# Layer 1 of a two-layer encoder: the memory's turns moved among the key/value products, turns of two blocks, and weight splits at other places

## The chip, the cores and the metric

One Trainium2 chip, all 8 cores. Five cores share the prompt of 512 tokens and three the sample of 256, so that each core answers for its own 128 rows of the output. The metric is device microseconds (us) of the slowest core. Before the change three runs took 1069.23 to 1070.13, median 1069.63.

## The reference, cut to what matters

```
for l in range(2):
    x = x + token_mixer(rms_norm(x, g_mix[l]), w_in[l], ..., w_out[l], cos, sin)
    x = x + cross_attention(rms_norm(x, g_cross[l]), mem, g_mem[l], w_cq[l], w_ckv[l], w_co[l])
    x = x + conv_ffn(rms_norm(x, g_ffn[l]), w_gu[l], ..., w_down[l])
return rms_norm(x, g_final)
```

The width is 1024. The token mixer projects to queries, keys and values, runs a banded attention of 8 heads of 64 (called A below) and three dilated ones mixed by their sums of exponentials, of 8 heads (B0 and B1, four heads each), normalises the two halves of the heads (oa and ob) and multiplies by w_out. The cross attention (X, 4 heads of 128) takes keys and values from 256 rows of normalised memory. The FFN has 2816 hidden columns, a convolution over three tokens on its gate, and an exact GELU.

## The kernel before, in words

**Work and its order.** Layer 0 is computed whole on each core, in 4 tiles of 128 tokens. Layer 1 needs keys and values of all tokens but everything else only for the core's own 128 rows. Two functions write out the order by hand as lists of items (first_layer, line 231, and second_layer, line 330); weave (156) and interleave (316) spread one list through another. Every engine walks the same list and does its own part of each item, so an item's place in the list is its place in the queue of each engine that takes part in it. Layer 1 goes: key/value products in five chunks of 16 (qkv_items, 174; chunk[0] to chunk[4], in the order A, B0 keys, B0 values, B1 keys, B1 values, lines 333 to 334); the own rows' queries (q1, rawq, prepq); the attention in steps of two units (paired_steps, 102: score, softmax, turn of the probabilities, exp, values, then take, normalise and a turn of the heads); the memory's values (memv) and keys (memk) for the cross attention, which fill those steps and the time after them; the output product (outa and outb, lin_items, 196); the cross query (q1 2); the cross steps (131); the FFN.

**Products.** Each float32 operand is held as a high and a low half, and a product is three matmuls: high by high, high by low, low by high (acts_first, 1118; the matmul is recorded as line 1103 or 1104). A float32 matmul, as the turns and the warm-up use it, has two records in the trace.

**Weights.** There are 216 tiles of 128x1024 float32 (512 KB). SyncE's queue (SP, lines 1027 to 1060) issues their loads in order, at line 1056, each once its landing slot is free. A landed tile is split by two items called part: the high half is a cast (line 853, ScalarE in layer 1), the low half a subtraction (line 850; VectorE, or GpSimd for the memory's and the last key/value weights: split_engines, 512). Landing slots are a ring of 4 (W_IN), and from layer 1's B0 values on four more in the place of the residual x (ring, 484; grow_in, 565). The last weights of layer 1, w_down, are used unsplit and land in six whole slots (whole_at, 816). Split tiles lie in 4 slots, and in 5 more once the last attention values are done. Plan (536) puts a tile's part items behind the last use of the tile whose split slot it takes; the five that take the new slots come right behind the values of B1 (lines 575 to 600), which is ahead of the take of those heads in the list.

**Turns.** A turn is a group of TensorE transposes into one of two PSUM banks (t_bank, 809; line 1197). ScalarE copies out the high half (lines 1499 and 1501), VectorE the low half (1706 and 1708). TensorE waits before a turn for the low half of the turn two before it (do, 1183). A turn of layer 1 has four blocks of 128, that of the cross heads (ox) two (turns, 209). A reader of the turned blocks waits by turned_done (1166).

**The memory.** memory_turned (223) loads 2 tiles of 128 rows, squares them, takes rstd (1602: some ten small VectorE operations), scales and turns them, four turns. In layer 1 the loads stand at the start of chunk 1, squares to scaling in chunk 2, and the turns in the attention's steps 4 to 6. The turned memory lies in XT, the place of the turned x (memt, 742).

**Others.** WARM (524) names items ahead of which TensorE does matmuls on the identity that nobody reads (keep_warm, 1169; line 1181). take copies the last heads out of PSUM on ScalarE (1531). normalise (1790 and on, VectorE) divides the heads, add (1807 and 1809, VectorE) adds a product to the residual. GpSimd adds the two parts of a rope (1067 and 1068), and at every rstd item waits for its result.

## Time and profile before

| | |
|---|---|
| runs | 1069.23, 1069.63, 1070.13 us |
| the profiled execution | 1070.31 us |
| span of the slowest core (core 6) | 1068.2 us |
| spans of the eight cores | 1063.4 to 1068.2 us |
| TensorE matmul (PE) busy | 1020.5 us, 96% |
| TensorE weight load (PEld) | 867.8 us, 81% |
| VectorE (DVE) | 606.9 us, 57% |
| ScalarE (ACT) | 476.7 us, 45% |
| GpSimd (POOL) | 325.1 us, 30% |
| moved by DMA | 122.09 MB, mean 114 GB/s |

All rows and times in the text are those of the slowest core's profiled execution, counted from the start of its span, unless another core is named. The time of an execution holds a little more than the span (1070.31 against 1068.2). Busy shares are means over the whole span, whereas the change lies in layer 1, which begins at about 720 us.

### The profile page before, as it was taken

To read this page: it belongs to the slowest core of one execution; us is meant where nothing else is said; L and a number is where in the kernel's file an instruction comes from. 1 tells how busy PE (TensorE), PEld (TensorE's weight loads), DVE (VectorE), ACT (ScalarE), POOL (GpSimd) and SP (SyncE) were. 2 spreads that over 40 slices of the span, in tenths; PEclk is the share of its full clock that TensorE was granted. 3 is DMA by queue.
4 is the path that set the end of the run, shared out by engine and by line. 5 is a ranking of instruction groups with operands and counts; after the bars stand their busy time and mean duration, and the time that the engine had idled before them with its cause. 6 is when DMAs were issued, how large, how long until landed. Compare 5 with 4: busy or idle time off the path is not lost. (4 is left out here: it accounts for less than half of the span.)

```text
span 1068.2 us, 16189 instructions; the slowest of 8 cores (1063.4 to 1068.2 us)
## 1 busy us (share of the span) xinstructions
PE 1020.5 (96%) x5972; PEld 867.8 (81%) x5972; DVE 606.9 (57%) x1178; ACT 476.7 (45%) x909; POOL 325.1 (30%) x170
## 2 busy tenths in 40 slices
PE   7999999998999999999999999999999988999997
PEld 7898999878888788888888888888888788877664
DVE  4546656674546667663156531642573667878672
ACT  3246756766455353222122321223454755655541
POOL 0543232113343224534444444443216103000000
PEclk9999999999999999999999999999999999999999
DMA  7421121212332123333323233233355115768981
GB/s 233 139 80 40 41 60 40 80 40 60 99 118 80 40 79 99 97 101 99 98 79 107 92 99 98 99 99 99 115 175 165 40 41 179 234 185 282 328 268 61
DMA packets 33915, 122.09 MB, mean 114 GB/s; under 512 B 3760, under 2 KB 3888, under 8 KB 33712
## 3 DMA queue, kind: packets, MB, share of 16 engines
q1 hardware_dynamic: 31968, 114.83, 34.1%
q10 hardware_dynamic: 1872, 6.24, 2.0%
q8 instruction: 50, 0.82, 0.3%
q14 instruction: 25, 0.20, 0.1%
HBM read 120.53 MB, written 0.52 MB: 113 GB/s over the span
## 5 line engine op out<-in xcount | busy, mean ns | idle before, releaser
L850 POOL TENSOR_TENSOR w_lo<-w_landed_tile,w_hi 128x1024 fp32r<-128x1024 f32 x113 | 273.6, 2424 | 446.9 <-ACT w_hi L853 400.6
L1104 PE MATMUL ps<-w_hi,x_turned 128*128 128x256 f32 (+1 forms) x1152 | 262.7, 312 | 8.5 <-DVE x_turned L1708 5.6
L1104 PE MATMUL ps<-x_turned,w_hi 128*128 128x512 f32 (+1 forms) x784 | 240.5, 388 | 0.3 <-DVE x_turned L1708 0.3
L853 ACT CAST w_hi<-w_landed_tile 128x1024 fp32r<-128x1024 f32 x132 | 138.4, 1049 | 185.6 <-PE ps L1104 180.7
L1104 PEld LDWEIGHTS ps<-w_hi,x_turned 128*128 128x128 f32 x1152 | 193.3, 193 | 18.3 <-issue 10.7
L1104 PE MATMUL ps<-w_lo,x_turned 128*128 128x256 f32 (+1 forms) x576 | 174.8, 304 | 0.0
L1104 PEld LDWEIGHTS ps<-x_turned,w_hi 128*128 128x128 f32 x784 | 145.6, 188 | 30.0 <-DVE x_turned L1708 0.7
L1104 PE MATMUL ps<-w_hi,regions 128*128 128x512 f32 (+1 forms) x532 | 159.5, 378 | 1.0 <-DVE regions L1708 0.7
L1104 PE MATMUL ps<-x_turned,w_lo 128*128 128x512 f32 (+1 forms) x392 | 151.8, 387 | 0.0
L1104 PEld LDWEIGHTS ps<-w_lo,x_turned 128*128 128x128 f32 x576 | 111.4, 193 | 3.1 <-issue 0.2
L1104 PEld LDWEIGHTS ps<-w_hi,regions 128*128 128x128 f32 x532 | 97.9, 188 | 19.3 <-ACT regions L853 0.9
L1104 PE MATMUL ps<-w_lo,regions 128*128 128x512 f32 (+1 forms) x266 | 99.7, 375 | 0.0
L1104 PE MATMUL ps<-regions 128*128 128x512 f32 (+4 forms) x498 | 92.2, 379 | 2.4 <-DVE regions L1795 1.5
L1104 PEld LDWEIGHTS ps<-x_turned,w_lo 128*128 128x128 f32 x392 | 73.6, 188 | 15.0
L1104 PEld LDWEIGHTS ps<-regions 128*128 128x128 f32 (+1 forms) x498 | 62.5, 187 | 18.4 <-issue 6.3
L1809 DVE TENSOR_TENSOR x_residual<-ps,x_residual 128x512 f32<-128x512 f32 x40 | 27.5, 688 | 87.2 <-PE ps L1104 86.9
L1499 ACT CAST probs_turned<-ps 128x512 fp32r<-128x512 f32 (+2 forms) x100 | 45.9, 496 | 53.0 <-PE ps L1197 52.8
L1538 ACT ACTIVATE probs<-probs,minus_maxima 128x512 f32<-128x512 f32 (+2 forms) x100 | 62.6, 632 | 9.4 <-DVE minus_maxima L1762 9.1
L1708 DVE SCALAR_TENSOR_TENSOR x_turned<-ps,eye_gains_sinks_valid,x_turned 128x512 fp32r<-128x512 f32 (+1 forms) x56 | 34.1, 633 | 53.0 <-ACT x_turned L1501 52.8
L1104 PEld LDWEIGHTS ps<-w_lo,regions 128*128 128x128 f32 x266 | 50.1, 188 | 9.0 <-issue 0.2
L1831 DVE SCALAR_TENSOR_TENSOR attention_out<-attention_out,masks_conv_pick 128x511 f32<-128x511 f32 x22 | 51.8, 2354 | 0.8
L1197 PE MATMUL ps<-eye_gains_sinks_valid,probs 128*128 128x128 f32 x320 | 48.4, 280 | 3.8 <-DVE regions L1708 2.6
(167 smaller groups left out, 1391.7 us busy)
## 6 DMA issues: line engine op xcount, KB each, us to landing
w_landed_tile<-weights_dram SPq DMA_DIRECT2D x154, 512.0 KB, 3.6
x_residual<-weights_dram SPq DMA_DIRECT2D x40, 512.0 KB, 6.1
scratch<-weights_dram SPq DMA_DIRECT2D x8, 512.0 KB, 8.3
probs<-weights_dram SPq DMA_DIRECT2D x6, 512.0 KB, 7.7
masks_conv_pick<-weights_dram SPq DMA_DIRECT2D x4, 512.0 KB, 5.7
attention_out<-weights_dram SPq DMA_DIRECT2D x4, 512.0 KB, 9.0
masks_conv_pick<-later_dram ACTq DMA_DIRECT2D x1, 1560.0 KB, 7.6
x_residual<-x_in_dram SPq DMA_DIRECT2D x4, 256.0 KB, 8.8
```

Of the source, the lines that this page charges most:

```text
L850: ins = eng.tensor_tensor(lo, src, hi.bitcast(F32), ALU.subtract)
L853: ins = eng.copy(hi, src) if plan.engines[i][0] == "act" else eng.tensor_copy(hi, src)
L1104: ins = pe.matmul(dst, lhsT, rhs, start=start, stop=stop, skip_group_check=True)
L1197: ins = pe.transpose(PS[:, t_bank(it), i * P:(i + 1) * P], s, EYE[:, :])
L1499: ins = nc.scalar.copy(hi, src)
L1538: nc.scalar.activation(p, p, ACT.Exp, bias=NB[:, col:col + 1], scale=-1.0, accum_out=DEN[:, col:col + 1]).then_inc(exp_done, 1)
L1708: ins = nc.vector.scalar_tensor_tensor(lo, src, gain, hi.bitcast(F32), ALU.mult, ALU.subtract)
L1809: nc.vector.tensor_tensor(x, bank, x, ALU.add).then_inc(added, 1)
L1831: settle([nc.vector.scalar_tensor_tensor(dst[:, 1:end], src[:, 0:end - 1], tap(n, 0), dst[:, 1:end], ALU.mult, ALU.add) for dst, src, n, e ...
```

## The change

**Memory.** In layer 1 the loads come behind the masks in chunk 0, the squares, rstd and scaling in chunk 0's second half and the start of chunk 1, and the four turns among products 4 to 11 of chunk 1. The turned memory gets a place of its own over X. The items pick and rstd of mix move accordingly, and the attention's fill is divided anew.

**Turns.** Those of out, cross and ffn have two blocks each, so there are twice as many, and their readers wait for each pair. The score of a cross head waits only for its own head's keys.

**Splits.** The first tile for the new slots is split behind the take of the last heads (one), their normalisation (three) and the rstd of ob (three); splits that fall due before the last of these are held back until behind it.

**Landing.** The ring is 4, then 6 from layer 1's first tile on, then 9; whole tiles land in X and the scratch. SP's waits for the first use of these places change with them.

**Warm-up.** Three bursts go with the memory's turns (6, 6 and 8), and three get shorter: 5 to 3, 14 to 4, 8 to 2.

```diff
+IN_MORE_L1, IN_MORE_LATE = 2, 3
...
-    return [("turn", l, what, k) for k in range(k0, k1, (2 if what == "ox" else 4) if l else 1)]
+    return [("turn", l, what, k) for k in range(k0, k1, blocks_turned(what) if l else 1)]
+
+def blocks_turned(what):
+    return 4 if what == "mix" else 2
...
-    items += [("rstd", l, "mix_all"), ("masks", l), ("sinks", l)] + flat(chunk[0][8:])
-
     memory = memory_turned(l)
-    items += [("pick", l, 0), ("pick", l, 1)] + flat(memory[:2])
-    items += flat(chunk[1][:8]) + squares(l, "mix") + flat(chunk[1][8:10]) + [("rstd", l, "mix")] + flat(chunk[1][10:])
-    items += turns(l, "mix", 0, KD) + flat(interleave(chunk[2], memory[2:-4]))
+    items += [("rstd", l, "mix_all"), ("masks", l), ("sinks", l)] + flat(memory[:2])
+    items += flat(chunk[0][8:12]) + flat(interleave(chunk[0][12:], memory[2:6]))
+    items += [("pick", l, 0), ("pick", l, 1)] + flat(memory[6:7]) + flat(interleave(chunk[1][:4], memory[7:9]))
+    items += flat(interleave(chunk[1][4:12], memory[9:])) + squares(l, "mix") + flat(chunk[1][12:])
+    items += turns(l, "mix", 0, KD) + flat(chunk[2][:4]) + [("rstd", l, "mix")] + flat(chunk[2][4:])
...
-    items += weave(steps[:4], fill[20:]) + weave(steps[4:5], memory[-4:-3]) + weave(steps[5:6], memory[-3:-1])
-    items += weave(steps[6:7], memory[-1:] + values[:4] + [squares_of(l, "oa"), [("rstd", l, "oa")]])
-    items += weave(steps[7:], values[4:KD] + [turns(l, "out", 0, 4)] + values[KD:] + lin_items(l, "outa", 0) + lin_items(l, "outa", 1))
+    items += weave(steps[:5], fill[20:]) + weave(steps[5:7], values[:KD] + [squares_of(l, "oa"), [("rstd", l, "oa")]])
+    items += weave(steps[7:9], [turns(l, "out", 0, 4)] + values[KD:])
+    items += weave(steps[9:], lin_items(l, "outa", 0) + lin_items(l, "outa", 1))
...
-    items += [("q1", l, 2, k) for k in range(4, KD)] + [("rawq", l, 2)] + flat(keys[12:]) + [("turn", l, "q1", 2)]
+    items += [("q1", l, 2, k) for k in range(4, KD)] + [("rawq", l, 2)] + flat(keys[12:13]) + [("turn", l, "q1", 2)]
+    items += flat(keys[13:])
...
-    ("turn", 1, "qk", "B0", 1, 1): (3, NEXT), ("qkv", 1, "B1", 1, 0, 1): (9, 3), ("turn", 1, "mem", 0, 0): (6, NEXT),
-    ("turn", 1, "mem", 1, 0): (6, NEXT), ("memv", 1, 0, 0): (8, NEXT), ("turn", 1, "probs", "B1", 3): (4, NEXT),
-    ("turn", 1, "heads", "B1", 0): (5, NEXT), ("turn", 1, "out", 4): (14, NEXT), ("score", 1, "X", 0): (8, NEXT),
+    ("turn", 1, "qk", "B0", 1, 1): (3, NEXT), ("qkv", 1, "B1", 1, 0, 1): (9, 3), ("turn", 1, "probs", "B1", 3): (4, NEXT),
+    ("turn", 1, "heads", "B1", 0): (3, NEXT), ("turn", 1, "out", 4): (4, NEXT), ("score", 1, "X", 0): (2, NEXT),
...
+STAGED = (("take", 1, "B1", 0),) + (("normalise", 1, "B1", 0),) * 3 + (("rstd", 1, "ob"),) * 3
...
-        self.grow_in = next(self.tile_index[tile_of(it)] for it in items if it[:4] == ("qkv", 1, "B0", 2)) + IN_SLOTS
+        self.first_l1 = next(self.tile_index[tile_of(it)] for it in items if it[:4] == ("qkv", 1, "A", 2))
+        last_rotated = next(self.tile_index[tile_of(it)] for it in items if it == ("qkv", 1, "B1", 2, KD - 1, 1))
+        late = last_rotated + 1 + IN_SLOTS + IN_MORE_L1
+        self.in_places = places_in_ring(len(self.split_tiles), IN_SLOTS,
+                                        [(self.first_l1, IN_MORE_L1), (late, IN_MORE_LATE)])
...
             if last is None:
-                last = "attention done" if s >= W_SLOTS else "start"
-            elif i >= self.grow_w + W_MORE:
+                last = "start"
+            if 0 <= s - self.grow_w < len(STAGED):
+                last = STAGED[s - self.grow_w]
+            elif i >= self.grow_w + len(STAGED):
...
-                self.items += after.get(told, [])
+                now = after.get(told, [])
+                if now and STAGED[-1] not in done and now[0][2] > self.grow_w:
+                    held += now
+                else:
+                    self.items += now
                 told += 1
-            if it == ("values", 1, "B1", 0):
-                self.items += after["attention done"]
+            if it in STAGED:
+                self.items += after[it]
+            if it == STAGED[-1]:
+                self.items += held
+                held = []
...
+        MEM_TURNED = nc.alloc_sbuf_tensor_at("memory_turned", [P, NT * D], F32R, offset=nc.sbuf_base - 4 * NT * D)
...
-            return parts(XT[:, 0:2 * KD * MEM] if l else R[:, R_B0:R_B0 + 2 * KD * MEM], KD)
+            return parts(MEM_TURNED[:, :] if l else R[:, R_B0:R_B0 + 2 * KD * MEM], KD)
...
-        whole_at = [MASKS[:, 2 * SEQ:2 * SEQ + TILE], SCR[:, 0:TILE], SCR[:, TILE:2 * TILE], AO[:, 3 * TILE:4 * TILE],
-                    PR[:, 0:2, :].rearrange("p a c -> p (a c)"), PR[:, 2:4, :].rearrange("p a c -> p (a c)")]
+        more_landing = [AO[:, 3 * TILE:4 * TILE], MASKS[:, 2 * SEQ:2 * SEQ + TILE]]
+        more_landing += [XT_WHOLE[:, n * TILE:(n + 1) * TILE] for n in (1, 2, 3)]
+        whole_at = [SCR[:, 0:TILE], SCR[:, TILE:2 * TILE]] + [X[:, t, :] for t in range(NT)]
...
                     sp.wait_ge(heads_out, number["values", 1, "B1", 0])
-                    sp.wait_ge(turned, number["turn", 1, "probs", "X", HX - 1])
-                    sp.wait_ge(lo_done, number["turn", 1, "mem", NM - 1, 1])
+                    sp.wait_ge(split_done, max(number["split", 1, "kx", HX - 1], number["split", 1, "vx", 1]))
+                elif IN_SLOTS <= i < plan.first_l1 + IN_MORE_L1:
+
+                    sp.wait_ge(hid_lo, NF)
+                    sp.wait_ge(maxed, number["softmax", 0, "B1", len(units(0, "B1")) - 1])
                 elif i >= IN_SLOTS:
 
-                    sp.wait_ge(picked, 2)
-                    sp.wait_ge(rs_ready, number["rstd", 1, "mix_all"])
+                    sp.wait_ge(v_low, plan.valued["prep", 1, "B1", 2, 1])
...
-                    if c != 1 and k % 4 == 0:
+                    if c != 1 and k % (2 if c == 2 else 4) == 0:
...
-                        if m == 0 and u == 0 and k % 4 == 0:
+                        if m == 0 and u == 0 and k % 2 == 0:
...
-                    if i == 0 and l:
-                        pe.wait_ge(split_done, number["split", l, "kx", HX - 1])
-                        turned_done(l, "q1", 2)
+                    if l:
+                        pe.wait_ge(split_done, number["split", l, "kx", h])
+                        if i == 0:
+                            turned_done(l, "q1", 2)
```

In the same way the two readers of out, cross and ffn turns wait per pair of blocks, and places_in_ring, a rotating list of slots that grows at given tiles, takes the place of ring and before_in_ring.

## Rows read from the trace of the kernel before

**Rows 1.** Windows core 6: us, PE, PEld, DVE, ACT, POOL busy, clock, DMA share.

```profile
842.40:861.50 19.10, 14.02 (x107) 11.27 (x105) 13.79 (x45) 13.36 (x40) 2.37 (x1) 1.00 0.10 29
...
886.30:926.70 40.40, 36.46 (x240) 32.68 (x239) 34.12 (x61) 26.96 (x45) 10.62 (x4) 1.00 0.71 221
...
951.00:1060.50 109.50, 107.67 (x468) 75.61 (x465) 69.93 (x124) 50.09 (x63) 0.00 (x0) 1.00 0.78 252
```

**Rows 2.** Groups of TensorE, 842.3 to 861.6: count, busy us, mean ns.

```profile
L1181 PE MATMUL ps<-eye_gains_sinks_valid 128*128 128x128 f32 x40 | 5.0, 275 | 0.0
```

**Rows 3.** The same groups, 886.3 to 927.

```profile
L1104 PE MATMUL ps<-regions 128*128 128x512 f32 x30 | 7.5, 396 | 0.3 <-DVE regions L1708 0.3
...
L1181 PE MATMUL ps<-eye_gains_sinks_valid 128*128 128x128 f32 x54 | 6.6, 277 | 1.0 <-DVE x_residual_own L1807 1.0
```

**Rows 4.** Waits of TensorE, 842.3 to 861.6: us, times, longest.

```profile
PE ps L1197 <- DVE probs_turned_low L1706: 2.7, 3, 1.2
...
PE ps L1197 <- DVE x_turned L1708: 1.6, 2, 0.9
```

**Rows 5.** Waits of TensorE, 886.3 to 927.

```profile
PE ps L1197 <- ACT heads_out L1531: 1.6, 1, 1.6
...
PE ps L1181 <- DVE x_residual_own L1807: 1.0, 1, 1.0
...
PE ps L1104 <- DVE x_turned L1706: 0.8, 1, 0.8
```

**Rows 6.** Timeline of ScalarE: start, us, instruction, count, [idle before it].

```profile
886.36 2.00 ACT L853 CAST regions<-x_residual 128x1024 fp32r<-128x1024 f32 x2 [2.69 <-PE ps L1104]
...
888.27 2.93 ACT L853 CAST regions<-w_landed_tile 128x1024 fp32r<-128x1024 f32 x3
...
891.11 0.58 ACT L1531 COPY heads_out<-ps 128x512 f32<-128x512 f32 x1
```

**Rows 7.** Timeline of VectorE, last values to first cross softmax.

```profile
888.47 2.60 DVE L850 TENSOR_TENSOR regions<-x_residual,regions 128x1024 fp32r<-128x1024 f32 x1 [3.47 <-ACT regions L853]
...
897.94 1.21 DVE L850 TENSOR_TENSOR w_lo<-w_landed_tile,w_hi 128x1024 fp32r<-128x1024 f32 x1
...
903.00 0.14 DVE L1606 TENSOR_SCALAR mean_squares<-sums 128x1 f32<-128x1 f32 x1
...
905.11 0.16 DVE L1612 SCALAR_TENSOR_TENSOR rstd<-newton,rstd 128x1 f32<-128x1 f32 x1
...
907.76 0.74 DVE L1807 SCALAR_TENSOR_TENSOR x_residual_own<-ps,rstd,x_residual_own 128x512 f32<-128x512 f32 x1
...
927.62 0.41 DVE L1762 CUSTOM_DVE_ANT_0 probs<-ps,zero 128x256 f32<-128x256 f32 x1
```

**Rows 8.** Timeline of GpSimd in the same stretch.

```profile
887.58 2.40 POOL L850 TENSOR_TENSOR regions<-x_residual,regions 128x1024 fp32r<-128x1024 f32 x1 [42.66 <-ACT regions L853]
```

**Rows 9.** Chain of waits: start, us, what it went through.

```profile
1001.89 14.20 DMA w_landed_tile<-weights_dram
```

**Rows 10.** Timeline of VectorE, k/v products and a memory turn.

```profile
767.86 0.42 DVE L1706 TENSOR_TENSOR regions<-ps,regions 128x256 fp32r<-128x256 f32 x1 [8.47 <-ACT regions L1499]
...
846.99 1.13 DVE L1708 SCALAR_TENSOR_TENSOR x_turned<-ps,eye_gains_sinks_valid,x_turned 128x128 fp32r<-128x128 f32 x4 [1.30 <-ACT x_turned L1501]
```

**Rows 11.** DMA issues: count, KB each, median us to landing.

```profile
attention_out<-mem_in_dram ACTq DMA_DIRECT2D x2, 512.0 KB, 6.4
```

**Rows 12.** Timelines of VectorE and ScalarE, end of layer 0.

```profile
708.94 0.69 DVE L1853 TENSOR_TENSOR regions<-attention_out,regions 128x512 fp32r<-128x512 f32 x1 [0.69 <-ACT regions L1572]
...
723.31 1.05 ACT L853 CAST w_hi<-w_landed_tile 128x1024 fp32r<-128x1024 f32 x1 [4.38 <-PE ps L1104]
```

**Rows 13.** Timeline of TensorE at the first FFN product.

```profile
947.91 0.47 PE L1104 MATMUL ps<-w_hi,regions 128*128 128x512 f32 x1 [0.70 <-DVE regions L1708]
```

**Rows 14.** Windows on core 3, columns as in the first group.

```profile
922.00:925.70 3.70, 2.36 (x17) 1.82 (x17) 3.24 (x9) 1.33 (x5) 0.00 (x0) 1.00 0.86 279
...
925.70:929.10 3.40, 3.40 (x18) 3.06 (x17) 1.65 (x7) 2.20 (x8) 0.00 (x0) 0.51 0.80 293
```

More of the change, by code:

```diff
@@ L481, in down_bank, with places_in_ring @@
     return 0 if (what, c) == (f"down{len(GROUPS) - 1}", 1) else DOWN_BANK
-def ring(i, slots, more, grow):
-    if i < grow:
-        return i % slots
-    return slots + i - grow if i < grow + more else ring(i - slots - more, slots, more, grow)
-def before_in_ring(i, slots, more, grow):
-    if grow <= i < grow + more or i < slots:
-        return None
-    return i - slots if i < grow else i - slots - more
+def places_in_ring(n, slots, growths):
+    order, held, size, out = list(range(slots)), {}, slots, []
+    for i in range(n):
+        for grow, more in growths:
+            if i == grow:
+                order = list(range(size, size + more)) + order
+                size += more
+        slot = order.pop(0)
+        order.append(slot)
+        out.append((slot, held.get(slot)))
+        held[slot] = i
+    return out
 def direct(tile):
@@ L547, in before_landing @@
             return self.whole_tiles[n] if n >= 0 else None
-        s = before_in_ring(self.split_index[i], IN_SLOTS, IN_SLOTS, self.grow_in)
+        s = self.in_places[self.split_index[i]][1]
         return None if s is None else self.split_tiles[s]
@@ L588, in __init__ @@
         ended = told = 0
+        held, done = [], set()
         for it in items:
+            done.add(it)
             if it in WARM:
@@ L695, in trunk_kernel @@
         mem_landed = [sem(f"mem_landed{b}") for b in range(NM)]
-        w_landed = [sem(f"w_landed{s}") for s in range(2 * IN_SLOTS)]
+        w_landed = [sem(f"w_landed{s}") for s in range(IN_SLOTS + IN_MORE_L1 + IN_MORE_LATE)]
         whole_landed = [sem(f"whole_landed{s}") for s in range(WHOLE_SLOTS)]
@@ L826, in landed_tile @@
                 return whole_at[slot], whole_landed[slot], 16 * in_count[i]
-            slot = ring(plan.split_index[i], IN_SLOTS, IN_SLOTS, plan.grow_in)
-            return W_IN[:, slot, :] if slot < IN_SLOTS else X[:, slot - IN_SLOTS, :], w_landed[slot], 16 * in_count[i]
+            slot = plan.in_places[plan.split_index[i]][0]
+            at = W_IN[:, slot, :] if slot < IN_SLOTS else more_landing[slot - IN_SLOTS]
+            return at, w_landed[slot], 16 * in_count[i]
         def split_tile(i):
-            slot = ring(plan.split_index[i], W_SLOTS, W_MORE, plan.grow_w)
+            slot = plan.w_places[plan.split_index[i]][0]
             if slot < W_SLOTS:
@@ L873, in turn_views @@
                     return [(hi[:, k + i, :], lo[:, k + i, :], bank[:, i * P:(i + 1) * P],
-                             gain_column(l, gain, k + i)) for i in range(4)]
+                             gain_column(l, gain, k + i)) for i in range(blocks_turned(what))]
                 return [(xt_all[0][:, k, :], xt_all[1][:, k, :], bank, gain_column(l, gain, k))]
@@ L919, in turn_sources @@
                 if l and what != "mix_all":
-                    return [rows(l, OWN)[:, (k + i) * P:(k + i + 1) * P] for i in range(2 if what == "ox" else 4)]
+                    return [rows(l, OWN)[:, (k + i) * P:(k + i + 1) * P] for i in range(blocks_turned(what))]
                 return [rows(l, t)[:, k * P:(k + 1) * P] for t in range(NT)]
@@ L1243, in do @@
                     if c == 0 and t in (0, OWN):
-                        turned_done(l, "ox" if what in ("coa", "cob") else "out", row if l else row + k)
+                        turned_done(l, "ox" if what in ("coa", "cob") else "out", row + k // 2 * 2 if l else row + k)
                     ins = acts_first(PS[:, dense_bank(("add", l, what, c, t)), :], [a[:, first + k, :] for a in xt(l, t)],
```

5 lines of the change are left out of this document (4 added, 1 removed).

## The prediction

> **What bounds the kernel now.** The page comes first, as in the table above: a span of 1068.2 us on the slowest core, with TensorE at work nearly all of it. The change touches layer 1 alone, so the windows of layer 1 come next. They give three kinds of stretch [rows 1]. From 951 to the last product TensorE is busy 107.67 of 109.50 us: dense, and whatever starts it earlier ends it earlier if its weights keep up. Between 842.4 and 861.5 it is busy 14.02 of 19.10 us, and between 886.3 and 926.7 it is busy 36.46 of 40.40 us.
>
> Busy is not useful, since part of it is warm-up: matmuls on the identity that nobody reads, all of line 1181. In the first stretch they take 5.0 us [rows 2] (each of these float32 matmuls has two records, so 40 are 20, of 0.25 us each), which with the idle 19.10 - 14.02 = 5.08 makes 10.1 us without useful products. In the second they take 6.6 us [rows 3], with the idle 3.94 some 10.5 us. The waits say what is late. In the first stretch it is VectorE's low halves of turned tiles, probabilities and memory alike [rows 4]: turns use two PSUM banks, so each waits until the low half of the turn two places before is out. In the second it is first the copy of the last heads [rows 5]: ScalarE had three casts of 2.93 us just ahead of it, and came to the copy at 891.11, nearly 5 us after the values' products had released the casts at 886.36 [rows 6]. VectorE was in the same state: its subtractions for these tiles stood in front of the heads' normalisation, and one took 2.60 us where 1.21 is usual [rows 7], because GpSimd ran a subtraction from 887.58 to 889.98 [rows 8]: VectorE's ended 1.1 us after GpSimd's, as if it had only then begun. VectorE is the second bound of that stretch.
>
> The dense end has a co-bound too: the chain of waits there runs through landings of weight tiles, such as one of 14.20 us [rows 9].
>
> **The change part by part.**
>
> Memory's turns out of the attention. Load, squares, rstd, scaling and four turns move to the k/v products. The three warm-up bursts around the turns go, 20 matmuls, and the waits at turns and first value product with them: -10.1. The attention steps then hold products of values. What is late next: a turn placed right behind a pair of probability turns. I count four such places in the new order (the two key turns of the third group, now one step apart with probability turns between; the first value product of the first group, with less fill ahead; the first of the two output turns). At the mean wait of such a turn, 2.7 / 3 = 0.9 [rows 4], that is 3.6. Bounds: none exposed (0), or seven, as many as steps have turns (6.3). Taken: 3.6, since the fill per step is smaller than where no wait showed. Sum **-6.5** (-10.1 to -3.8).
>
> The same turns among k/v products. The four turns' own TensorE time moves along, net nothing. Each turn has four blocks: 1.13 us on VectorE [rows 10], about as much on ScalarE before it. With two banks the second memory turn waits for the first's low half, and the query turns behind them wait for the others: **+1.5**. Bounds: 0 if the products between cover all, 4.5 if each turn exposes its 1.13.
>
> The steps ahead of them cost nothing if covered. The two loads leave ScalarE's queue earlier, past one weight cast; at 6.4 us to landing [rows 11] issued at about 751, behind the squares of the residual, they are there by 758, and the squares behind them hold up the first value high halves by about that. VectorE idles 8.47 us before 767.86 [rows 10], which takes rstd and scaling (under 4). GpSimd now waits for that rstd before its next rope addition; its result is asked for only after 767. If the landing were 3 us later the first memory turn would wait as long.
>
> Landing slots. Tiles of layer 1 land in a ring of 6, later 9, where it was 4, later 8. SP's queue now waits for layer 0's last low half of the hidden layer (708.94) before its first layer-1 tile, which is cast only at 723.31 [rows 12]: covered. Nothing later is issued behind another wait than a slot's: 0. Whole tiles need the keys' last split, done long before their turn in the queue: 0.
>
> Splits at the taking, the normalisation, the rstd. ScalarE copies the heads at once, TensorE has two outputs' first products in between, and VectorE normalises some 6 us earlier. Yet the subtractions are delayed, not removed. Behind the normalisation come two (2.4), an addition (0.74), the output turns' low halves (1.13), the keys' split (0.4), the rstd (903.00 to 905.27, 2.3), then four subtractions in a row, two of them new in this place, with GpSimd's in the middle: 4 x 1.21 + 1.2 for one held until GpSimd ends; then the addition that the cross turns wait for. By these rows it ends some 22 us after the values' products, as in the trace (908.50 against 886.3) [rows 7]. From there to the first cross softmax (927.62) VectorE's work is unchanged. So TensorE's saving of up to 10.5 - 2.2 (nine warm-ups left, at 0.25) = 8.3 us turns into one wait of about 4 us at the first cross turn. **0**, bounds -8.3 (VectorE is never late) and +2 (the last key's split now stands behind the query turn and holds a subtraction ahead of the softmax).
>
> By the Trainium skill, GPSIMD Engine Reference, Key points, only VectorE instructions with two SBUF inputs or in a two-port mode collide with GpSimd; by it the additions out of PSUM are free and one subtraction is held (+1.2), where all held would be +2.4; by that rule, the held one in the trace agrees.
>
> One output product of three matmuls, 3 x 7.5 / 30 = 0.75 [rows 3], moves from ahead of the values to behind them, into that cover: **-0.75**.
>
> Turns of two blocks. The first FFN product waited 0.70 us [rows 13] for four blocks; it will need two: **-0.7** (0 if the subtraction now between the two turns takes it back). The other such turns lie in VectorE's cover.
>
> Sum: -6.5 + 1.5 + 0 - 0.75 - 0.7 = -6.45. The profiled execution took 1070.31, so 1063.9; that is 0.68 over the median of the runs, 1069.63, and on that scale the forecast is **1063.2**. The dense end passes the gain on only if the transfers move along. They restart when splits free slots, which moves with TensorE, and the ring has one slot more, so I let all of it pass.
>
> **The rivals.**
>
> VectorE is not late after the heads. For it: TensorE's waits there name ScalarE and one addition. Against it: VectorE is busy 34.12 of 40.40 us [rows 1] with the same work to do. All of -8.3 would give 1054.9, half of it 1059. Chance 0.2.
>
> Transfers bound the end. For it: the landings in the chain, and a DMA share of 0.78 over the whole end [rows 1]. If the stream does not start earlier nothing is gained: 1069.6. Against it: it is issued behind splits that move. Chance 0.1.
>
> The turns expose what they carry: all bounds at the bad end (-3.8 + 4.5 - 0.75 - 0.7) give 1068.9, half of that 1066. Chance 0.14.
>
> The clock falls. Of 47 warm-ups in the two stretches nine stay, and a new wait of 4 us stands at the cross turn. On core 3 the granted clock fell to half, 1.2 GHz, for 3.4 us at 925.7, after TensorE had been busy 2.36 of 3.70 us [rows 14]. One such spell costs 1.7 us of TensorE time, which VectorE's lateness partly covers. Should the engine stay at 1.2 GHz from the cross turn to the first cross score, its products would take twice as long: 927.6 - 908.5 = 19 us less eight warm-ups and a wait of 0.8 [rows 5] are 16, so 1063.2 + 16 - 4 = 1075. It decides from 13 us at the low level on, half of which is the gain. For it speaks that it fell there already; against it, that each spell ended by itself. By the Trainium skill, TensorE: Matmul & The Clock Gate, Part 1, the throttled state is the default and activity lifts it, so fewer warm-ups speak against the change. Chance 0.06.
>
> **How the numbers follow.** The forecast has 0.5. The range 1057.5 to 1068.5 holds it with its bounds, over half of the first rival and most of the third. A measurement tells 0.2%, 2.1 us, from no change. Faster: 0.5 + 0.2 + 0.1 of the third; same: transfers and a little of the third, 0.12; slower: the clock and 0.02 of the third, 0.08. The forecast's own range is 1060 to 1066.
>
> **What would show it.** Right: no burst and no wait over 1 us where the memory was turned in the attention; memory turns near 768 to 775 with waits of 0.5 to 1; the heads copied within 1 us of the values' end; a wait of 3 to 5 us before the first cross turn, on an addition of VectorE. Wrong: that wait missing (then the time is under 1060), or landings later against the casts in the FFN than before (then over 1066), or a clock of 0.5 on most cores around the cross scores.

## The result, and the profile after

Four runs of the changed kernel took 1086.21, 1086.42, 1089.30 and 1109.47 us, median 1087.86; the kernel before took 1069.23 to 1070.13 beside it, median 1069.82 in four. The ratio, taken with the two shorter runs, is 1.0155 (1.0130 to 1.0179): 1.6% longer, where 1063.2 was forecast. The page of the profiled execution (1086.42 us), its first lines and TensorE's clock by slices:

```profile
span 1084.6 us, 16041 instructions; the slowest of 8 cores (1059.0 to 1084.6 us)
...
PE 1035.4 (95%) x5896; PEld 876.6 (81%) x5896; DVE 606.2 (56%) x1178; ACT 477.6 (44%) x909; POOL 328.5 (30%) x170
...
PEclk9999999999999999999999999999999997788888
```

TensorE has 76 instructions fewer than before and is busy 15 us longer; the last slices show why. The cores of the same execution:

```profile
core 0: 1059.0 us, clock 0.992
core 1: 1063.6 us, clock 0.992
core 2: 1084.5 us, clock 0.961
core 3: 1084.6 us, clock 0.962
core 4: 1084.3 us, clock 0.961
core 5: 1082.7 us, clock 0.962
core 6: 1082.5 us, clock 0.962
core 7: 1076.3 us, clock 0.962
```

Core 0 ends earlier than any core before (1063.4 to 1068.2) and core 1 with the earliest of those; the other six end 13 to 21 us later than core 1, at a lower clock. Windows on core 3 (columns as in [rows 1]; the clock is the third value from the right):

```profile
898.00:902.00 4.00, 0.12 (x1) 0.00 (x0) 4.00 (x3) 0.86 (x2) 1.23 (x1) 0.81 0.50 143
902.00:904.00 2.00, 0.61 (x3) 0.64 (x4) 2.00 (x3) 0.00 (x0) 0.00 (x0) 0.50 0.91 305
904.00:907.00 3.00, 3.00 (x10) 2.42 (x9) 2.57 (x6) 2.91 (x7) 0.00 (x0) 0.50 0.94 239
908.00:910.00 2.00, 2.00 (x16) 1.92 (x15) 1.35 (x2) 0.68 (x1) 1.67 (x1) 1.00 1.03 313
...
932.00:1072.00 140.00, 138.43 (x550) 101.91 (x550) 81.09 (x142) 57.44 (x75) 0.00 (x0) 0.81 0.67 207
```

TensorE stands still for 5.3 us, comes back at 1.2 GHz (0.50), has full clock at 908, and from about 910 to 1073 runs at 0.81 (but for 3.4 us at 0.50 from 928). (The 0.81 of the first window is a mean over a fall inside it; that of the last is held throughout.) Cores 2 to 5 all do this. Core 6 has no 0.81 there, but one long before any code that the change touches:

```profile
40.00:196.00 156.00, 155.77 (x1140) 145.34 (x1139) 83.12 (x238) 82.99 (x206) 49.03 (x38) 0.81 0.17 49
202.00:258.00 56.00, 52.89 (x345) 42.93 (x344) 39.25 (x95) 36.63 (x85) 9.73 (x4) 1.00 0.19 57
...
932.00:1072.00 140.00, 133.53 (x641) 99.67 (x641) 94.56 (x176) 68.30 (x101) 0.00 (x0) 1.00 0.70 233
```

In plain words: each of these four runs holds cores with such a long stretch at 0.81, the kernel before has them too in other runs (beside experiments 1 to 4 in 14 of 25, beside experiment 12 in 7 of 7, there at 1100 us and more), and taken again beside the kernel before the changed kernel is at 0.9995 (0.9985 to 1.0004; experiment 11). So two questions follow: whether the change brings the 0.81, and where its 6.45 us went apart from it. Below, "every core at 0.98 or more" marks runs in which no core's mean clock fell under that; the kernel before took 1070.5 us in the median of such runs beside experiments 1 to 4 (11 runs, 1069.96 to 1071.94) and 1070.4 beside 9 to 11 (12 runs, 1069.81 to 1071.13).

For the second, each core's layer 1 was cut in three: from its first turn to its first softmax (the k/v products and the start of the attention), from there to the first cross softmax, and from there to the end of the last matmul. The times of these instructions are in each core's timeline; lowest, highest and, in brackets, median of the eight cores, in us:

```
                                     first       second      third
before                         93.9-93.9 (93.9)   105.4-105.9 (105.4)  132.0-133.9 (132.7)
changed, experiment 11        96.9-102.8 (100.1)   97.0-98.6 (97.3)    131.3-132.8 (132.3)
1 warm-ups in the stop        96.9-102.8 (100.7)   95.4-96.8 (95.4)    131.3-133.6 (132.2)
2 before, bursts cut           93.9-93.9 (93.9)   104.1-106.1 (105.6)  132.0-134.3 (132.9)
3 splits at the values        96.8-103.2 (100.1)   94.7-96.2 (94.7)    131.3-134.7 (132.4)
4 bursts as before           100.5-103.3 (101.4)  100.0-101.6 (100.1)  131.3-132.1 (131.4)
7 memory in the attention      93.9-93.9 (93.9)   107.0-107.4 (107.1)  131.4-133.3 (132.3)
8 turns of four               97.0-103.0 (100.4)   96.7-97.5 (97.1)    132.0-134.0 (132.0)
9 memory's order, splits       96.6-96.6 (96.6)    94.7-96.2 (94.8)    131.3-135.2 (133.9)
10 memory's order alone        96.6-96.7 (96.6)    97.2-98.5 (97.4)    131.3-134.2 (131.6)
12 memory's order, warm-ups    96.6-96.6 (96.6)    95.4-97.0 (95.4)    131.3-132.4 (131.8)
```

The first stretch, equal to 0.1 us on all cores before, now spreads over 6 us.

From here on lines are those of the changed kernel: L1136 is a product's matmul (1104 before), L1229 a turn (1197), L1739 and L1741 a turn's low half (1706 and 1708), L1762 a values' low half (1729 before, where 1762 was a softmax; that is now L1795), L880 and L883 a split's two halves (850 and 853), L1840 an addition to the residual (1807), and L1639 to L1645 the small operations of an rstd.

TensorE's waits on core 3, 745 to 790 us, changed kernel:

```profile
PE ps L1136 <- DVE regions L1762: 3.6, 2, 2.9
PE ps L1229 <- DVE regions L1739: 1.1, 1, 1.1
PE ps L1229 <- DVE memory_turned L1741: 0.8, 1, 0.8
```

The slowest core before, core 6, has in the same window only:

```profile
PE ps L1197 <- POOL scratch L1068: 0.8, 1, 0.8
PE ps L1197 <- DVE regions L1706: 0.3, 1, 0.3
```

The first of the three is for a values' low half of chunk 0, and most of it is one wait:

```profile
765.02 0.35 PE L1136 MATMUL ps<-w_hi,x_turned 128*128 128x256 f32 x1 [2.87 <-DVE regions L1762]
```

Core 0 has only the other two. VectorE's timeline on core 3 shows what held it:

```profile
757.80 0.60 DVE L1762 SCALAR_TENSOR_TENSOR regions<-ps,rstd,regions 128x128 fp32r<-128x128 f32 x2
758.70 0.16 DVE L1679 TENSOR_TENSOR sums<-sums 128x2 f32<-128x2 f32 x1 [0.30 <-ACT squares_unused L1517]
...
760.28 2.30 DVE L1644 TENSOR_TENSOR newton<-newton,rstd 128x2 f32<-128x2 f32 x1
...
764.28 0.60 DVE L1762 SCALAR_TENSOR_TENSOR regions<-ps,rstd,regions 128x128 fp32r<-128x128 f32 x2
```

The memory's rstd stands between the low halves of the two value products. One of its operations on 128x2 elements, usually 0.16 us, took 2.30, beside GpSimd's subtraction:

```profile
760.23 2.34 POOL L880 TENSOR_TENSOR w_lo<-w_landed_tile,w_hi 128x1024 fp32r<-128x1024 f32 x1 [1.40 <-ACT w_hi L883]
```

On core 0 the memory landed earlier (at most 5.4 us after the issue, against 7.2 on core 3), the rstd ran from 755.46 to 757.99, and GpSimd's subtraction began only at 758.06: the same queue, and no wait. The other cores fall in with this. In the seven profiles with this order (the changed kernel's three, experiments 1, 3, 4 and 8), one operation of the rstd was held for over 2 us on 43 of 56 cores, and each of these has a wait of 2.3 us or more for the values' low half; the 13 others have none, and a first stretch of 96.8 to 97.0 us. On 17 of the 43 the clock also fell to 0.50 in or behind the wait, for 3.4 or 6.8 us.

In the attention, 835 to 882 us on core 3, TensorE is busy 44.11 of 47.00 us and no burst is left where the memory was turned; its longest wait there is 1.3 us:

```profile
835.00:882.00 47.00, 44.11 (x354) 39.76 (x354) 30.48 (x76) 29.02 (x63) 4.78 (x2) 1.00 0.38 113
```

Behind the last values, TensorE's waits on core 3 from 881 to 926 us, beside [rows 5]:

```profile
PE ps L1229 <- DVE x_residual_own L1840: 5.3, 1, 5.3
PE ps L1136 <- DVE minus_maxima L1795: 1.7, 1, 1.7
PE ps L1229 <- ACT heads_out L1556: 0.2, 1, 0.2
```

Most of the waits of before are now one of 5.3 us ahead of the first cross turn. VectorE's timeline up to the addition that ends it, beside [rows 7]:

```profile
895.77 1.23 DVE L880 TENSOR_TENSOR regions<-w_landed_tile,regions 128x1024 fp32r<-128x1024 f32 x1 [0.21 <-ACT w_hi L883]
896.91 3.40 DVE L880 TENSOR_TENSOR w_lo<-w_landed_tile,w_hi 128x1024 fp32r<-128x1024 f32 x1
900.24 2.35 DVE L880 TENSOR_TENSOR w_lo<-anded_where_x_was_turned,w_hi 128x1024 fp32r<-128x1024 f32 x2
902.51 0.74 DVE L1840 SCALAR_TENSOR_TENSOR x_residual_own<-ps,rstd,x_residual_own 128x512 f32<-128x512 f32 x1
```

Four subtractions in a row, one of them held while GpSimd ran (895.92 to 899.23), then the addition, which ends at 903.25, some 21.6 us after the last values' products (881.6).

### The profile page after: what moved, and what is told of

It is laid out like the page before. It is cut to its first block and busy times, and to the rows that moved or that the text cites. A ratio compares the mean times of both kernels' runs of the same rounds, so it can differ in the third digit from the quotient of the medians.

```text
span 1084.6 us, 16041 instructions; the slowest of 8 cores (1059.0 to 1084.6 us)
## 1 busy us (share of the span) xinstructions
PE 1035.4 (95%) x5896; PEld 876.6 (81%) x5896; DVE 606.2 (56%) x1178; ACT 477.6 (44%) x909; POOL 328.5 (30%) x170
## 5 line engine op out<-in xcount | busy, mean ns | idle before, releaser
L880 POOL TENSOR_TENSOR w_lo<-w_landed_tile,w_hi 128x1024 fp32r<-128x1024 f32 x115 | 282.2, 2457 | 453.0 <-ACT w_hi L883 406.8
L1136 PE MATMUL ps<-w_hi,x_turned 128*128 128x256 f32 (+1 forms) x1088 | 250.9, 313 | 10.2 <-DVE x_turned L1741 4.5
L1136 PE MATMUL ps<-x_turned,w_hi 128*128 128x512 f32 x768 | 237.6, 391 | 0.3 <-DVE x_turned L1741 0.3
L883 ACT CAST w_hi<-w_landed_tile 128x1024 fp32r<-128x1024 f32 x133 | 139.6, 1052 | 176.4 <-PE ps L1136 173.5
L1136 PEld LDWEIGHTS ps<-w_hi,x_turned 128*128 128x128 f32 x1088 | 183.3, 193 | 20.5 <-issue 12.9
L1136 PEld LDWEIGHTS ps<-x_turned,w_hi 128*128 128x128 f32 x768 | 143.1, 188 | 29.9 <-DVE x_turned L1741 0.7
L1136 PE MATMUL ps<-w_lo,x_turned 128*128 128x256 f32 (+1 forms) x544 | 165.6, 304 | 0.0
L1136 PE MATMUL ps<-w_hi,regions 128*128 128x512 f32 (+1 forms) x532 | 163.4, 386 | 0.2 <-DVE regions L1739 0.2
L1136 PE MATMUL ps<-x_turned,w_lo 128*128 128x512 f32 x384 | 149.5, 389 | 0.0
L1136 PEld LDWEIGHTS ps<-w_hi,regions 128*128 128x128 f32 x532 | 101.0, 194 | 18.9 <-issue 0.4
L1136 PEld LDWEIGHTS ps<-w_lo,x_turned 128*128 128x128 f32 x544 | 105.3, 194 | 2.8
L1136 PE MATMUL ps<-w_lo,regions 128*128 128x512 f32 (+1 forms) x266 | 101.8, 383 | 0.0
L1136 PE MATMUL ps<-regions 128*128 128x512 f32 (+4 forms) x498 | 99.5, 396 | 2.0 <-DVE regions L1828 1.5
L1136 PEld LDWEIGHTS ps<-x_turned,w_lo 128*128 128x128 f32 x384 | 72.1, 188 | 15.0
L1136 PEld LDWEIGHTS ps<-regions 128*128 128x128 f32 (+1 forms) x498 | 68.4, 200 | 18.8 <-issue 5.3
L1136 PEld LDWEIGHTS ps<-w_lo,regions 128*128 128x128 f32 x266 | 51.7, 194 | 9.2 <-issue 0.3
L1741 DVE SCALAR_TENSOR_TENSOR x_turned<-ps,eye_gains_sinks_valid,x_turned 128x512 fp32r<-128x512 f32 x40 | 29.6, 748 | 47.9 <-ACT x_turned L1534 47.8
L1229 PE MATMUL ps<-eye_gains_sinks_valid,probs 128*128 128x128 f32 x320 | 48.9, 282 | 2.3 <-DVE regions L1741 2.0
L1603 ACT ACTIVATE attention_out<-attention_out 128x512 f32<-128x512 f32 x22 | 13.9, 634 | 84.2 <-DVE attention_out L1867 84.2
```

The costliest lines, as they stand in the source:

```text
L880: ins = eng.tensor_tensor(lo, src, hi.bitcast(F32), ALU.subtract)
L883: ins = eng.copy(hi, src) if plan.engines[i][0] == "act" else eng.tensor_copy(hi, src)
L1136: ins = pe.matmul(dst, lhsT, rhs, start=start, stop=stop, skip_group_check=True)
L1229: ins = pe.transpose(PS[:, t_bank(it), i * P:(i + 1) * P], s, EYE[:, :])
L1603: nc.scalar.activation(gelu[b], gate[b], ACT.Gelu).then_inc(gelu_done, 1)
L1741: ins = nc.vector.scalar_tensor_tensor(lo, src, gain, hi.bitcast(F32), ALU.mult, ALU.subtract)
```

## The experiments

**1. Fill the stop.**

```diff
-    ... ("score", 1, "X", 0): (2, NEXT),
+    ... ("score", 1, "X", 0): (2, NEXT), ("turn", 1, "cross", 0): (22, NEXT),
```

> Edit: 22 warm-up matmuls (5.5 us) ahead of the first cross turn, where TensorE waited 5.3 us. Theory A (the stop lowers the clock, and the return of several cores from it brings the long spell at 0.81): no granted clock of 0.5 near 900 us, no spell at 0.81 from 910 us on any core, time 1062 to 1067 us, since the wait was there anyway. Theory B (the spell at 0.81 comes from denser work in the k/v products and the attention, whatever happens at the cross turn): cores still fall to 0.81 near 910 us, time 1084 to 1090 us. Theory C (the chip was in another condition and the kernel is not the cause): the kernel before, on the same chip, shows mean clocks near 0.96 too.

The ratio came out at 0.9895 (0.978 to 1.001), with stretches at 0.81 among the runs of both kernels; the three runs with every core at 0.98 or more took 1067.68 to 1069.55. The wait is down to 0.4 us, and the clock holds through it (windows on core 3):

```profile
898.00:904.00 6.00, 5.63 (x38) 4.99 (x37) 5.11 (x11) 4.58 (x9) 1.54 (x1) 1.00 0.99 381
904.00:907.00 3.00, 3.00 (x22) 2.69 (x21) 2.81 (x4) 1.88 (x5) 0.88 (x1) 1.00 0.68 212
```

The second stretch falls from 97.3 to 95.4 us: the half clock behind the stop cost 1.9 us. That much of theory A holds. But one of the four runs still had four cores with stretches at 0.81 (1174.62 us).

**2. The kernel before with the shorter bursts.**

```diff
-    ("turn", 1, "heads", "B1", 0): (5, NEXT), ("turn", 1, "out", 4): (14, NEXT), ("score", 1, "X", 0): (8, NEXT),
+    ("turn", 1, "heads", "B1", 0): (3, NEXT), ("turn", 1, "out", 4): (4, NEXT), ("score", 1, "X", 0): (2, NEXT),
```

> Edit: the kernel before with only the three shorter warm-up bursts of the change (heads 5 to 3, out 14 to 4, cross score 8 to 2). Theory A: the stop ahead of the out turn grows from about 1.6 us to over 4 us, so the clock falls to 0.5 near 892 us on most cores; whether 0.81 follows depends on how many come back together; time 1070 to 1090 us. Theory B: the work is no denser than before, so no spell at 0.81 and at most 2 us more than before from half clock: 1069 to 1072 us.

1.0039 (0.9966 to 1.0112); runs with every core at 0.98 or more: 1070.52 to 1071.67. The clock fell to 0.5 between 887 and 900 us on six cores, as theory A has it, and the second stretch stayed at 105.6: what the bursts took, the wait and the half clock take. Stretches at 0.81 came in six of ten runs, much as in 14 of 25 of the kernel before.

**3. Splits at the values.**

```diff
-STAGED = (("take", 1, "B1", 0),) + (("normalise", 1, "B1", 0),) * 3 + (("rstd", 1, "ob"),) * 3
+STAGED = (("values", 1, "B1", 0),) * 5
```

> Edit: the changed kernel with its splits put back right behind the last values (five at once, ahead of the take), the shorter warm-up bursts kept. Theory A: the stop moves to the heads and out turns, 4 to 6 us in all, and the clock still falls; with 0.81 on some cores, 1070 to 1090 us. If the splits' new places alone made the 5.3 us stop, the wait at the cross turn is under 1 us here and no core falls to 0.81 near 910 us. Theory B: 0.81 near 910 us as in the changed kernel, 1084 to 1090 us.

0.9957 (0.988 to 1.0034); with every core at 0.98 or more 1066.34 to 1068.67. The wait at the cross turn is 0.8 us, and waits of 2.0 and 0.8 stand at the heads and the out turn instead; on core 3 the addition ends at 902.60 where the changed kernel's ended at 903.25, so VectorE is late either way. The second stretch is 94.7: the splits' new places lose 2.6 us of what the rest of the change gains, 1.9 of it by the clock behind the stop, since it is 95.4 with the stop filled. Between the values and the cross turns the half clock shows on two cores only, at 885 and 889 us. And yet five of the ten runs had cores at 0.81 (1079.46 to 1196.07 us), without a stop of 5 us.

**4. The bursts as long as before.**

```diff
-    ("turn", 1, "heads", "B1", 0): (3, NEXT), ("turn", 1, "out", 4): (4, NEXT), ("score", 1, "X", 0): (2, NEXT),
+    ("turn", 1, "heads", "B1", 0): (5, NEXT), ("turn", 1, "out", 4): (14, NEXT), ("score", 1, "X", 0): (8, NEXT),
```

> Edit: the changed kernel with the three bursts as long as before (heads 5, out 14, cross score 8). Theory A: 2.5 us of the burst ahead of the out turn come out of the wait at the cross turn, which falls from 5.3 to about 2.5 us; the clock falls on fewer cores or not at all, time 1063 to 1070 us. Theory B: as in the changed kernel, 1084 to 1090 us.

A miss: the stop stayed at 5.3 us, the clock still fell behind it on all eight cores, and the second stretch grew by 2.8 us; nine runs with every core at 0.98 or more took 1069.79 to 1073.89. A burst ahead of the out turn does not come out of the later wait; the addition ended 24.3 us after the values on core 3, against 21.6, presumably since the chain of VectorE's work to it passes through that turn. And the same stop brought stretches at 0.81 in one run of ten only.

**5. The change again.** No edit.

> The changed kernel itself, unaltered, beside the kernel before on one chip. Theory A (the stop at the cross turn brings the long spells at 0.81): most runs hold cores with a mean clock of 0.96 or less and take 1080 us or more, clearly oftener than the kernel before (which had such cores in 14 of 25 runs on the chip of the first four experiments). Theory C (the spells come with the chip's condition, whatever the kernel): such cores turn up in a share of the runs like that of the kernel before, and runs in which every core stays at 0.985 or more take 1066 to 1069 us, 2 to 4 us less than the same runs of the kernel before.

1067.81, 1071.18, 1069.59 and 1071.38 us: four runs with the stop and the half clock near 900 us, none with 0.81. Beside them the kernel before had such cores in six of seven runs. Theory A's second half is at odds with this.

**6. The memory's rstd later, and the warm-ups.**

```diff
-    items += flat(chunk[0][8:12]) + flat(interleave(chunk[0][12:], memory[2:6]))
-    items += [("pick", l, 0), ("pick", l, 1)] + flat(memory[6:7]) + flat(interleave(chunk[1][:4], memory[7:9]))
-    items += flat(interleave(chunk[1][4:12], memory[9:])) + squares(l, "mix") + flat(chunk[1][12:])
+    items += flat(chunk[0][8:]) + [("pick", l, 0), ("pick", l, 1)]
+    items += flat(chunk[1][:2]) + flat(memory[2:7]) + flat(chunk[1][2:4]) + flat(memory[7:9]) + flat(chunk[1][4:6])
+    items += flat(interleave(chunk[1][6:14], memory[9:])) + squares(l, "mix") + flat(chunk[1][14:])
```

> Edit: the memory's squares, rstd and scaling stand behind the first two products of chunk 1, so that the first values' high and low halves go ahead of them; and 22 warm-ups ahead of the first cross turn. Theory: the wait of 2.5 to 2.9 us that five cores show near 762 us for a values' low half goes, on every core, and with it the half clock at 762 to 768 us; from layer 1's first turn to the attention's fourth from last softmax pair the slow cores lose 4 to 6 us. Runs with every core at 0.985 or more: 1063 to 1066 us. Rival (the memory's turns only wait later instead, for the scaled memory): the same 2.5 us stand at the first memory turn, 1067 to 1069 us.

1065.59 to 1066.67 in four runs. The spread over the cores is gone (98.9 to 100.5), but both were half right: the wait for the values' low half is gone, and 2.0 us stand at the first memory turn, with a half clock at 770 us on six cores. The squares were now behind the copies of the own rows on ScalarE and began at 761.31 on core 3, where they had begun at 754.88.

**7. The memory back in the attention.** The items of chunks 0 to 2, of the attention's steps, and the three bursts as before the change; the rest changed.

> Edit: the changed kernel with the memory's loads, squares, rstd, scaling and turns where they were before the change, the fill of the attention's steps as before, and the three warm-up bursts around them. The forecast's term: attention to first cross softmax 6.5 us longer plus the turns' own 2.4 us, so some 9 us; the k/v products 1.5 us plus 2.4 us shorter. If the memory's place among the k/v products costs what its waits show, k/v are 3 to 8.7 us shorter, most on the cores that waited for a values' low half.

One run, 1072.06 us. The second stretch is 107.1, 9.8 us longer than the changed kernel's, the first 93.9 on all cores, 3.0 to 8.9 shorter. The stop of 5.3 us is there too, and the second stretch is 1.7 us longer than the kernel before's. The memory's move gains what was forecast in the attention and, on the slow cores, gives nearly all of it back ahead of it.

**8. Turns of four.**

```diff
-    return 4 if what == "mix" else 2
+    return 2 if what == "ox" else 4
...
```

> Edit: the changed kernel with turns of four blocks for out, cross and FFN. The forecast's term: from the first cross softmax to the end 0.7 us longer, the wait at the first FFN product back at 0.7 us. Rival (the two-block turns pay nothing, since a subtraction now stands between them): same length within 0.2 us. The stop at the first cross turn stays at 5 us by either.

One run, 1068.63 us. TensorE's wait ahead of the first FFN product is back at 0.7 us (L1136 behind L1741), and yet the third stretch is 132.0, against 132.3: the rival holds, the two-block turns pay nothing here.

**9. The memory's order, and the splits at the values.** As the sixth, with the squares ahead of the copies, no warm-ups, and the third's splits.

```diff
+    items += flat(chunk[0][8:]) + flat(memory[2:6]) + [("pick", l, 0), ("pick", l, 1)]
+    items += flat(chunk[1][:2]) + flat(memory[6:7]) + flat(chunk[1][2:4]) + flat(memory[7:9]) + flat(chunk[1][4:6])
...
```

> Edit: the changed kernel with two parts put otherwise: the memory's squares stand behind chunk 0 and ahead of the two copies of the own rows, its rstd and scaling behind the first two products of chunk 1; and the splits stand right behind the last values again. Theory from the stage lengths so far: layer 1's first turn to the attention's marker 96.8 us on all cores (as on the cores of the changed kernel that did not wait), from there to the first cross softmax 94.7 (as with the splits at the values), then 132.2; so 324 us on every core against 332 before, and 1062 to 1064 us where every core keeps a mean clock of 0.985 or more. Rival (the memory turns wait for their scaled rows, as in the sixth experiment): 99 to 100 us in the first stretch and 1064 to 1067 us.

0.994 (0.9918 to 0.9961), 0.6% shorter than the kernel before: 1063.07 to 1065.43 in the three runs with every core at 0.98 or more (the fourth had four cores below, 1163.68). The first two stretches are as expected, 96.6 and 94.8; the third is 133.9 in the median and up to 135.2. The chain of waits that ended last, on core 0, runs through landings of weight tiles:

```profile
974.17 12.51 DMA anded_where_x_was_turned<-weights_dram
...
989.34 10.05 DMA w_landed_tile<-weights_dram
...
1008.51 11.35 DMA w_landed_tile<-weights_dram
```

So does that of the kernel before [rows 9], so the chain alone does not show that they took the 2 us. Six of the eight cores ran 3.4 us or more at half clock near 920 us, against two in experiment 10; the same end takes 131.3 us without such a spell and 132.3 with one, where TensorE's other waits are alike. On core 0 TensorE also waited 3.0 us for ScalarE ahead of turns, against 1.1 in experiment 10, and ScalarE had waited 3.8 us for a landing before the longest of these. So landings are a part of it, on some cores.

**10. The memory's order alone.** As the ninth, with the splits at the change's places.

> Edit: as the ninth, but with the splits at the change's own places. First stretch 96.8 us on all cores, second 97.1 with the stop of 5 us and the half clock near 900 us, end 132.2: a run of 1064 to 1067 us. If the wait for the values' low half comes from the memory's late landing and not from the place of its rstd, the first stretch stays at 99 to 101 us on several cores.

1064.64 us with every core at 0.98 or more (another run had four cores below). The first stretch is 96.6 us on every core, though VectorE's rstd was still held once beside GpSimd. The low halves now go ahead of it (VectorE on core 3):

```profile
758.79 0.60 DVE L1762 SCALAR_TENSOR_TENSOR regions<-ps,rstd,regions 128x128 fp32r<-128x128 f32 x2
...
761.35 2.32 DVE L1644 TENSOR_TENSOR newton<-newton,rstd 128x2 f32<-128x2 f32 x1
```

So it was the place of the rstd, with landing and GpSimd only deciding which cores paid.

**11. The change a third time.** No edit.

> The changed kernel once more, on whatever chip this is. Theory C (spells at 0.81 come whatever the kernel): cores with a mean clock of 0.97 or less in some runs or none, in no larger a share than in the kernel before beside it; the other runs 1067 to 1071.5 us. Theory A: in most runs, 1084 us or more.

0.9995 (0.9985 to 1.0004): 1068.21 to 1070.80 in nine runs, and one of ten with cores at 0.81, as one of 13 of the kernel before. Cores of its profiled execution:

```profile
core 3: 1059.9 us, clock 0.988
...
core 5: 1059.5 us, clock 0.989
core 6: 1068.7 us, clock 0.983
```

Core 6 waited 3.3 us for the values' low half and ran 6.8 us at half clock behind that wait; core 3 did neither.

**12. The memory's order, and the warm-ups.** As the tenth, with the first's burst.

> Edit: as the tenth experiment (the memory's rstd and scaling behind the first two products of chunk 1, the splits at the change's places), and 22 warm-ups in the stop ahead of the first cross turn. If the stop costs by the clock alone, the half clock near 900 us goes and the second stretch falls from 97.3 to about 95.4 us, first stretch 96.6, and the runs take 1063 to 1065 us. If the landings of the weights already set the end, as on some cores of the ninth experiment, the last stretch grows from 131.6 to over 133 us by what the second loses, and the runs take 1064.5 to 1066 us.

The best run of all: 1062.76 us, with 96.6, 95.4 and 131.8; the second reading (landings) did not show. Its other three runs, and all seven of the kernel before beside them, had cores with stretches at 0.81, so the ratio of 0.9682 (0.939 to 0.9974) measures mostly those. Cores without such a stretch took at most 1061.8 us here, and 1068.5 in the kernel before.

## Why the prediction was wrong, point by point

Of the 24.7 us between the forecast and the recorded median, some 17.8 go with the 0.81: without such a stretch the changed kernel takes 1070.04 in the median (experiment 11, nine runs). The other 6.8 are the forecast gain that did not come, and they belong chiefly to two terms of the sum, the second and third below.

**Memory's turns out of the attention (-6.5) and one output product (-0.75): right.** With the turns' own 2.4 us (four of 0.60), which move along, and VectorE's lateness at 0, the forecast for the second stretch was -9.65. With the stop filled it is 105.4 to 95.4, -10.0, and putting the memory back costs 9.8 (experiment 7).

**Splits (0): the wait was forecast, its price was not.** The prediction said that TensorE's savings turn into one wait of about 4 us on an addition of VectorE; it came, 5.3 us long, and the addition ended 21.6 us after the values for the 22 forecast. But here a single wait of that length was not the same as several short ones with work between: the clock fell to 1.2 GHz behind it, on all cores, and that took 1.9 us. The second stretch fell by 8.1 us and not by 9.65. The prediction had a price for one such spell, 1.7 us, but put it into a rival with a chance of 0.06 and let VectorE's lateness cover part of it. The spell lasted some 4 us past the addition, where TensorE was busy again (3.00 of 3.00 us from 904), so 1.9 us of it stayed uncovered and belonged into the sum. A clock of 0.5 on most cores around the cross scores was among its signs of being wrong, and it showed on all eight, from the cross turns on.

**Memory's turns among the k/v products (+1.5, +3.9 with the turns' own time): the mis-sized term, and the one that decides.** Measured +3.0 to +8.9 by core, and the slowest core sets the time. The turns themselves cost no more than forecast: on the cores without the wait the stretch is +3.0, and core 3 of the recorded profile turns the memory from 769.63 to 777.02 us with a wait of 0.8, much as forecast. The prediction looked at waits of turns, and at a late landing as a wait of the first memory turn; it costed the rstd at nothing since VectorE was idle. It did not ask what is queued behind the rstd on VectorE: the second values' low half, for whose PSUM bank TensorE waits. That wait and the half clock behind it on some cores are the rest: in experiment 11 the two slowest cores, 102.2 and 102.8 us, ran 3.4 and 6.8 us at 0.50 there, and the slowest without took 101.2. In order alone (experiment 10) the stretch is +2.7 on all cores.

**Turns of two blocks (-0.7): a miss.** The wait went, the stretch did not get shorter (132.3 us, and 132.0 with turns of four, in one run).

**The sum without the 0.81.** Median core: +6.2 - 8.1 - 0.4 = -2.3. The slowest core of experiment 11 has 102.8 + 98.4 + 132.8 = 334.0 against 331.4 to 333.2 before, and began layer 1 at 726.9, where cores of before began at 723.9 to 728.3: 0.9995, no change that can be measured. With both steps mended (experiment 12) the slowest core without a stretch at 0.81, over all its runs, is 6.7 us ahead of that of the kernel before, 1061.8 against 1068.5. That is near the -6.45 of the forecast, but it is another kernel than the one forecast.

**The 0.81 of the recorded runs.** No term and no rival of the prediction has it. That the change causes it, by its stop (theory A), looked likely from the profile, where four cores fall to 0.81 some 8 us after they come back. It doesn't hold: kernels with the same stop had such cores in 0 of 4, 1 of 10, 1 of 2 and 1 of 10 runs (experiments 5, 4, 10 and 11); without a stop of that length, experiment 3 had them in 5 of 10 and the kernel before in 7 of 7 beside experiment 12; and cores 6 and 7 of the very profile had theirs in layer 0. Why all four recorded runs had them, while the four of the kernel before beside them did not, stays open.

**VectorE not late (0.2): no.** The addition's end within 0.7 us of itself in experiment 3 and in the changed kernel shows VectorE as the bound of that stretch.

**Transfers bound the end (0.1): not in the changed kernel.** Once two other steps were mended, in experiment 9, landings took a part of the gain back on some cores; in experiment 12 they did not.

## What to carry to other kernels

Before a short chain of small operations is moved into an idle engine's queue, list what stands behind it there and which bank or slot that frees: here 13 operations of some 0.16 us, one of them held beside another engine, delayed a 0.6 us piece of work for which the main engine waited, on those cores whose load came late. When scattered waits are gathered into one, price the clock behind it, or fill it: here one wait of 5.3 us cost 1.9 us more than its length. And a program on eight cores is as slow as its slowest: a term that hits some cores by chance counts at its upper end.

## What the runs showed of the hardware

The granted clock has a third value in these runs beside 1.00 and 0.50. On cores 2 to 5 of the recorded profile it was 0.81 from about 910 to 1073 us, on cores 6 and 7 from about 38 to 199: 161 to 163 us each time. It came and went on both cores of a pair (2 and 3, 4 and 5, 6 and 7) within 1 us, by each core's own count. On core 3 it stretched the way from the first cross softmax to the end from 132 to 151.8 us. By the Trainium skill, TensorE: Matmul & The Clock Gate, Part 1, a current limiter takes a whole die to 13/16 of the clock when a third core of it begins dense matmuls, and holds it while the load lasts. 13/16 is 0.8125, and the value agrees. The scope does not: cores 0 and 1 had no such stretch while 2 and 3 of the same die were at 0.81; cores 6 and 7 went back to 1.00 at 199 us and did not return to 0.81 under load, though they had spells at 0.50; and in the profiled execution of before eight cores were busy for 1000 us with no such stretch.

Operations of VectorE with both inputs in SBUF were held here while GpSimd ran, small ones too: one on 128x2 elements took 2.30 us where 0.16 is usual. An addition that reads PSUM took its usual 0.75 us (889.29 on core 3) while GpSimd worked from 888.96 to 891.63. By the Trainium skill, GPSIMD Engine Reference, Key points, VectorE instructions with two SBUF inputs collide with GpSimd's, and the trace agrees; of the four subtractions ahead of the cross turn, too, only the one that came up while GpSimd ran was held (3.40 us at 896.91).
